# One accumulated output product per recurrent step, in a hybrid GLA / RWKV-7 backbone on one Trainium2 core

## What was changed

The two output products go to one region of PSUM in bank 5. A product of one row of zeros with 256 or 128 columns of constants opens the region (`start=True`), both output products accumulate onto it, and ScalarE copies the sum to SBUF once, after the second product. VectorE's add and the semaphores of the first copy are gone. TensorE waits for that copy before the next step's row of zeros and, after step 3, before a product of the next pair's inverse, which also uses bank 5.

```diff
+            ZERO = area(ARENA - T - P, P)
 ...
 # steps_act
                     act.activation(ZV[h, 0, x:x + w], lanes_of(SOLVED_BANK, w, h), ACT.Copy, scale=-1.0).then_inc(s_sw, 1)
-                    act.wait_ge(s_oz, c * 4 + (s + 1))
-                    act.wait_ge(s_sv, c * 4 + (s + 1))
-                    act.activation(OS[:, x:x + w], lanes_of(SOLVED_BANK, w, slice(0, P), 256), ACT.Copy).then_inc(s_ozc, 1)
+                    act.wait_ge(s_out, c * 4 + (s + 1))
+                    if s == 0 and c:
+                        act.wait_ge(s_osum, c)
+                    act.activation(OS[:, x:x + w], lanes_of(OUT_BANK, w, slice(0, P)), ACT.Copy).then_inc(s_os, 1)
                     if s == 1 and j is not None:
                         act.wait_ge(s_op, j)
                         inputs_act(act, j)
 ...
 # steps_dve
-                    dve.wait_ge(s_out, c * 4 + (s + 1))
-                    dve.wait_ge(s_ozc, c * 4 + (s + 1))
-                    dve_o(dve.tensor_tensor(OS[:, x:x + w], OS[:, x:x + w], lanes_of(SOLVED_BANK, w, slice(0, P)), ALU.add))
-                    dve.sem_inc(s_os, 1)
                     if nx is not None and s == 1:
                         blocks_dve(dve, nx, 1)
 
             @block.vector
             def _(dve):
+                dve.memset(ZERO, 0.0).then_inc(s_zero, 1)
 ...
 # steps_pe
                     if s:
                         pe.wait_ge(s_os, c * 4 + s)
+                    else:
+                        pe.wait_ge(s_inv, c * NINV + NINV)
+                    pe.matmul(bank(OUT_BANK, CH * len(lanes_at(s))), ZERO[0:1, :], C[0:1, 0:CH * len(lanes_at(s))],
+                              start=True, stop=False)
                     for g, h, x, a, d, n in ln:
-                        mm = pe.matmul(bank(SOLVED_BANK, CH, 256 + CH * a)[h], ZV[:, g, x], RM[:, g, d, n], start=True, stop=True)
-                    mm.then_inc(s_oz, 1)
+                        pe.matmul(bank(OUT_BANK, CH, CH * a)[h], ZV[:, g, x], RM[:, g, d, n], start=False, stop=False)
 ...
-                    pe.wait_ge(s_ozc, c * 4 + (s + 1))
                     if s == 0:
                         pe.wait_ge(s_m1, c + 1)
                     for g, h, x, a, d, n in ln:
-                        mm = pe.matmul(bank(SOLVED_BANK, CH, CH * a)[h], ZV[h, g, x], m1[h, d, n], start=True, stop=True)
+                        mm = pe.matmul(bank(OUT_BANK, CH, CH * a)[h], ZV[h, g, x], m1[h, d, n], start=False,
+                                       stop=a == ln[-1][3])
                     mm.then_inc(s_out, 1)
 ...
                         if s == 3:
+                            pe.wait_ge(s_os, c * 4 + 4)
                             left_pe(pe, nx, 1, 1)
```

More of the change, by code:

```diff
@@ L2171, in build @@
         LEFT_BANKS, RIGHT_BANKS, SIDE = (4, 5), (4, 5), 6
-        STATE_BANK, SOLVED_BANK = 3, 7
+        STATE_BANK, SOLVED_BANK, OUT_BANK = 3, 7, 5
         LORA_BANKS, FIRST_BANKS, FIRST_SIDE = (3, 7, 3, 7), (3, 4, 5, 6), 0
@@ L2486, in build @@
          s_cc, s_inv, s_dt, s_ll, s_ls, s_lr, s_mk, s_bo, s_bon, s_rt, s_vr, s_kt, s_bk, s_rh, s_rhs, s_so, s_sv, s_sw, s_st,
-         s_zu, s_zd, s_oz, s_ozc, s_out, s_os, s_osum, s_mean, s_cen, s_osq, s_var2, s_vs, s_rstd, s_pd, s_po) = (
+         s_zu, s_zd, s_zero, s_out, s_os, s_osum, s_mean, s_cen, s_osq, s_var2, s_vs, s_rstd, s_pd, s_po) = (
             sem("rw_" + name) for name in (
@@ L2494, in build @@
                 "rhs_ready", "rhs_stored", "solved_ready", "solved_stored_by_dve",
-                "solved_stored_by_act", "step_state_ready", "state_updated", "state_decayed", "step_out_of_state_ready",
-                "step_out_of_state_stored", "step_out_ready", "step_out_stored", "out_sum_ready", "out_mean_ready",
+                "solved_stored_by_act", "step_state_ready", "state_updated", "state_decayed", "zero_row_cleared", "step_out_ready", "step_out_stored", "out_sum_ready", "out_mean_ready",
                 "out_centred", "out_squares_ready", "out_square_sums_ready", "out_logs_ready", "out_scale_ready",
@@ L2906, in steps_pe @@
             def steps_pe(pe, c, nx, j):
+                if c == 0:
+                    pe.wait_ge(s_zero, 1)
                 pe.wait_ge(s_si[c % 2], c // 2 * 32 + 32)
```

## What the kernel has to compute

```python
def rwkv_scan(r, w, k, v, kk, a, s0):
    def step(s, inp):
        r_t, w_t, k_t, v_t, kk_t, a_t = inp
        sa = jnp.einsum('bhvk,bhk->bhv', s, -kk_t)
        s = s * w_t[:, :, None, :] + sa[..., None] * (kk_t * a_t)[:, :, None, :] + v_t[..., None] * k_t[:, :, None, :]
        return s, jnp.einsum('bhvk,bhk->bhv', s, r_t)
    ...
```

## The kernel as it stood

| | before |
|---|---|
| median of 3 runs | 1512.42 us |
| the profiled execution's own time | 1510.55 us |
| its span in the profile | 1508.8 us |
| mean granted TensorE clock | 0.983 |
| TensorE busy, 760 to 1040 us | 248.5 of 280 us |
| ScalarE busy, 760 to 1040 us | 191.9 us |
| VectorE busy, 760 to 1040 us | 183.7 us |

### One profiled run, no edit

One profiled execution on the slowest core, in us unless ns is written; L12 is line 12 of the kernel. 1 busy time (PEld: TensorE's weight loads), 2 busy tenths in 40 slices (PEclk: granted clock), 3 DMA queues, 4 the chain that ended last, 5 costly groups with the idle time before them and its releaser, 6 DMA issues. The chain is left out here.

```text
span 1508.8 us, 41386 instructions
## 1 busy us (share of the span) xinstructions
PE 1397.9 (93%) x17800; PEld 891.5 (59%) x17800; DVE 555.5 (37%) x1405; ACT 515.2 (34%) x1162; POOL 332.2 (22%) x360
## 2 busy tenths in 40 slices
PE   6999999989999998999989888998989899999996
PEld 3655765645555554555567777777755655555553
DVE  2053222622111114713146666667624411211126
ACT  3254331322111111311356676776422211211112
POOL 0045200100000001300255776766310200000012
PEclk9999999999999999999999999999999999999998
DMA  9637552999999998332100000000035799999991
GB/s 392 270 119 287 213 207 88 377 366 389 379 373 368 381 377 353 141 140 102 38 4 6 7 6 5 7 5 6 7 142 208 293 364 372 375 366 379 377 398 53
DMA packets 54613, 329.63 MB, mean 218 GB/s; under 512 B 6742, under 2 KB 10326, under 8 KB 19288
## 3 DMA queue, kind: packets, MB, share of 16 engines
q1 hardware_dynamic: 45008, 294.77, 50.4%
q0 software_dynamic: 5248, 19.01, 3.3%
q10 hardware_dynamic: 4232, 14.04, 2.4%
HBM read 305.62 MB, written 22.16 MB: 217 GB/s over the span
## 5 line engine op out<-in xcount | busy, mean ns | idle before, releaser
L1679 PE MATMUL ps<-ring,arena 128*64 128x256 f32 x2048 | 242.2, 384 | 6.0 <-ACT arena L1794 4.9
L1679 PEld LDWEIGHTS ps<-ring,arena 128*64 128x64 f32 x2048 | 141.8, 137 | 96.2 <-issue 35.1
L1689 PE MATMUL ps<-ring,arena 128*32 128x128 f32 x4096 | 131.8, 275 | 0.0
L1883 DVE TENSOR_TENSOR arena<-arena,ps 64x256 f32<-64x256 f32 (+1 forms) x128 | 40.6, 358 | 246.0 <-ACT arena L1800 246.0
L1715 PE MATMUL ps<-ring,arena 128*64 128x512 f32 x512 | 129.8, 605 | 0.0
L1799 ACT ACTIVATE arena<-ps 64x256 f32<-64x256 f32 x64 | 24.2, 378 | 307.1 <-PE ps L1679 307.1
L1933 POOL DMA_INDIRECT arena<-moe_rows,arena x12 | 11.4, 953 | 521.3 <-DMA moe_rows<-arena 518.3
L1689 PEld LDWEIGHTS ps<-ring,arena 128*32 128x32 f32 x4096 | 106.0, 110 | 25.9 <-issue 24.6
L1807 ACT ACTIVATE arena<-ps 32x256 f32<-32x256 f32 x128 | 47.9, 374 | 160.3 <-PE ps L1715 159.2
L1898 DVE COPY arena<-ps 64x512 f32<-64x512 f32 x64 | 44.0, 688 | 108.9 <-PE ps L1715 108.2
L1721 PE MATMUL ps<-ring,arena 128*32 128x256 f32 x1024 | 71.3, 388 | 0.0
(11 more groups left out here) (371 smaller groups left out, 2487.3 us busy)
## 6 DMA issues: line engine op xcount, KB each, us to landing
ring<-wstream SPq DMA_DIRECT2D x270, 1024.0 KB, 7.6
moe_rows<-arena ACTq DMA_DIRECT2D x28, 384.0 KB, 7.1
arena<-moe_tokens POOLq DMA_DIRECT2D x12, 512.0 KB, 6.6
arena<-wfirst SPq DMA_DIRECT2D x3, 1024.0 KB, 17.5
moe_rows<-arena ACTq DMA_DIRECT2D x4, 512.0 KB
XT<-xT SPq DMA_DIRECT2D x2, 768.0 KB, 5.3
consts<-cst SPq DMA_DIRECT2D x1, 1488.0 KB, 23.3
yT<-HT SPq DMA_DIRECT2D x3, 384.0 KB, 3.2
```

What stands on the lines that cost most here:

```text
L1679: mm = pe.matmul(bank(h, 256)[HD * x:HD * x + HD], TOKE[:, k, 0:MANY], w[:, kk, x, :], start=k == 0, stop=k == KC - 1)
L1689: mm = pe.matmul(bank(2 + h, P)[FEW * x:FEW * x + FEW], TOKE[:, k, MANY:CAP], w[:, kk, x // 2, x % 2 * P:x % 2 * P + P], start=k == 0, sto ...
L1883: hid = dve.tensor_tensor(x, x, bank(b, GU - 256 if b > 1 else 256)[HD:P], ALU.mult)
```

## A guess before measuring

The prediction took no engine alone as the bound, but lateness in the ring of hand-overs between TensorE, VectorE and ScalarE. About +0.4 us in each of six pairs, near zero elsewhere, made +2.5 us: 1515 us, range 1506 to 1525 us.

## Timing with the edit

The kernel needs nearly the same time, 0.43% more.

| | before | after |
|---|---|---|
| median of 20 runs | 1511.93 us | 1517.24 us (1511.12 to 1525.12) |
| ratio after / before | | 1.0043 (95% interval 1.0031 to 1.0055) |
| the profiled execution's own time | 1510.55 us | 1517.13 us |
| its span in the profile | 1508.8 us | 1515.3 us |
| mean granted TensorE clock | 0.983 | 0.981 |

The kernel is slower by 0.43%: 5.3 us between the medians, 6.5 us by the ratio. The first view of the kernel after is its groups by line, 760 to 1040 us (busy, mean | idle before, releasers).

The account below looks back on a forecast made before the run.

Parts of the forecast that it names:

- The products with zeros cost 0.25 us in step 1 and 0.1 us in step 3: On TensorE between right-hand side and solve: the added product puts about 0.25 us on the ring in step 1, 0.1 in step 3.
- the ring: In the recurrent core, a step's hand-overs between TensorE, VectorE and ScalarE; who is late in it was said to count.
- That step 0 hides its product: In step 0, which waits for ScalarE, the product with zeros was to add little.
- VectorE's add stood ahead of the copy in step 2, worth 0.42 us, and the gain is lost: In step 2 on VectorE: removing the add ahead of the right-hand side's copy gains 0.42 us, which later delays use up.
- Step 2's decays end later, and the state product starts about 0.4 us later: Behind ScalarE's moved activations: decays end near 895.9 instead of 894.7 us; state product 0.1 us later, about 0.4 with step 1's delay.
- In step 3 only 0.1 us is added: In step 3, between right-hand side and solve: the product with zeros adds 0.1 us.
- After step 3 the new wait and the lost one cancel: After step 3 on TensorE: the added wait and the removed wait for the first copy were to balance.
- The pairs without those activations lose near nothing: In pairs without ScalarE's activations for a later pair: a loss near zero, against about 0.4 us in the six others.
- The sum, +2.5 us: Over the kernel: about +0.4 us in each of six pairs, near zero in the others, giving 1515 us.
- The rival that gave 1506 us: In 8 pairs: ScalarE's delay stays hidden, gains of 0.42 and 0.4 us count, about 0.8 us each; no chance of its own.

## Afterwards

### Why the prediction went the right way and was too small

**The measured cause.** The loss comes from two costs, and each of them alone makes the kernel before slower. By the ratios the larger are the products with zeros, though the intervals overlap: put alone into the kernel before they give a ratio of 1.0055 (1.0032 to 1.0078). The other is ScalarE's order, as the output copy now waits for the second product and stands ahead of four activations for a later pair: holding these back alone in the kernel before gives 1.0031 (1.0010 to 1.0051). The changed kernel stands at 1.0043 (1.0031 to 1.0055), and with both costs out at 0.9976 (0.9954 to 0.9998). In the core's pairs the order weighs more: a pair of heads takes 41.72 us before and 43.08 us after, 42.12 us with the activations ahead of the copy and 42.42 us without the products with zeros.

**Step by step.**

- *The products with zeros cost 0.25 us in step 1 and 0.1 us in step 3: too small in step 1, too large in step 3.* The forecast took the 0.81 us of a 128x384 product and put 0.45 us for 256 columns and 0.25 us for 128; by columns alone it would have been 0.54 and 0.27 us. From the 0.45 us it took the 0.20 us for which TensorE had idled ahead of the solve. In the trace after, TensorE's next weight load follows 0.63 us behind that of the product with zeros in step 1 (885.52 to 886.15 us). That load itself starts 0.61 us behind the one of the right-hand side's product (884.91 us), where the first output product's had started 0.46 us behind it (888.65 to 889.11 us), so what the idle time saved had been lost ahead of it. From the copy of the right-hand side to the store of the solution, step 1 takes 1.85 us instead of 1.21 us: 0.64 us came onto the ring. This is the term that was mis-sized. In step 3 that stretch is 1.25 us with the products with zeros alone in the kernel before, and 1.27 us without them: they cost nothing there. That step 0 hides its product held: the copy of step 1 comes at 5.62 us in both kernels.
- *VectorE's add stood ahead of the copy in step 2, worth 0.42 us, and the gain is lost: held.* The gain was 0.57 us, from step 1's store to step 2's copy, and step 1's 0.64 us used it up.
- *Step 2's decays end later, and the state product starts about 0.4 us later: held.* It starts 12.62 us behind the copy of step 0 before and 13.09 us after, 0.47 us later. The parts were other than forecast: with the activations ahead of the copy it still starts at 12.84 us, so ScalarE's order gives 0.25 us of it, where the forecast had 0.1 us.
- *In step 3 only 0.1 us is added: failed.* Copy to store grew by 0.78 us, from 1.27 to 2.05 us. The forecast followed the two activations of step 1 to the decays, but not the two of step 2 to the engine that waits for them. GpSimd's product of the key factors starts when they end; it now runs from 895.53 to 896.64 us, and VectorE's multiplication, which starts at 895.81 us, ends at 896.85 us: 1.04 us instead of 0.36 us, and the store of the solution stands behind it. With GpSimd held until that store and nothing else moved, the multiplication took 0.36 us and the pair 42.38 us. The other 0.1 us is there with both costs out, too (1.37 us).
- *After step 3 the new wait and the lost one cancel: held.* From step 3's store to the next pair's first copy it is 26.12 us before and 26.22 us after.
- *The pairs without those activations lose near nothing: failed, and the products with zeros are what they lose.* The seventh pair took 42.54 us instead of 41.32 us, and 41.77 us with only the products with zeros taken out of the changed kernel; in all three the clock stood at 1.2 GHz for some 6.8 us of it. The last pair took 14.95 us instead of 12.74 us from its first copy to its last store, and 12.83 us without the products. About 1 us of this comes at the high clock: with the activations ahead of the copy the granted clock stayed at 1.00 until behind the last store (1106.55 us), and the pair took 13.73 us. The rest came where the clock was low: in the changed kernel it is 0.50 from 1106 us on, ahead of the copy of step 3 at 1107.82 us. From 1100 to 1120 us the mean granted clock is 0.74 after and 0.91 before; the kernel before with products with zeros alone shows 0.74 as well, the changed kernel without them 0.91.
- *The sum, +2.5 us.* Undisturbed, six pairs of 1.36 us alone make 8.2 us. The medians show 5.3 us, the ratio 4.7 to 8.3 us. That 1517.24 us lies so near to the forecast 1515 us is in part luck: the pairs lost over three times the sum.

The rival that gave 1506 us, in which the delays stay hidden and the gains count, was to win 6.4 us. The kernel with both costs out comes to half of that, 1506.98 us beside 1510.13 us. There, too, most of the gain of VectorE's add went into a meeting with GpSimd: 41.33 us in the first pair, without one, and some 41.7 us in the others.

**What stays open.** The two spans differ by 6.5 us: the core starts 5.37 us earlier after (its first copy at 793.89 and 799.26 us, though the work ahead of it is the same; the eight profiles scatter from 793.9 to 805.6 us), the seven periods add 7.27 us, the last pair 2.21 us, and the part behind it 2.4 us. Two of the first six periods before hold a stretch at 1.2 GHz (42.80 and 42.73 us instead of 41.7 us) and none of those after, so the undisturbed loss is over 9 us in the seven. Why the medians show less than the pairs and the end of the core together, one profile for each kernel cannot tell. Nor does the time follow the pairs in two runs: with the activations ahead of the copy the six pairs win 5.8 us, with GpSimd held 4.2 us, and the ratios, 1.0042 and 1.0044, stay where the change had them. It was not tried either why the clock stays low for longer at the end of the core in the kernels with products with zeros: TensorE was not less busy ahead of it (4.63 of the 6 us up to 1104 us after, 4.17 us before).

### What to carry to other kernels

When an instruction moves later in one engine's order, follow each instruction behind it to every engine that waits for it, and look for what these will then run beside: here the activations that moved cost most through a GpSimd product that nobody waited for at once. A product that only opens an accumulation is priced at its place in the order by the gap between the weight loads around it, not by its columns alone. The Trainium skill's page "PSUM — Partial Sum Buffer", section "PSUM: the matmul accumulator", states that groups on disjoint columns may share a bank when only the first product issued in that bank and quadrant of 32 partitions carries the start flag. By that the row of zeros might be spared; no run here shows it.

### What the runs showed of the hardware

In these traces a VectorE addition or multiplication with two inputs from SBUF that starts while a GpSimd product runs does not end until that product has ended. It showed in three places, each time with VectorE's end 0.21 us behind GpSimd's: in the changed kernel the multiplication ended at 896.85 us behind a product that ended at 896.64 us; with the activations held back in the kernel before, an addition ended at 906.65 us behind 906.44 us; with both costs out, an addition ended at 893.05 us behind 892.84 us. Alone these instructions take 0.32 to 0.37 us. VectorE's masked stores of the inverse, which read one of their inputs from PSUM, have a mean of 549 and 550 ns in the two kernels, and none of them stretches beside GpSimd. It works the other way too: held until VectorE's store, the GpSimd product took 1.17 us instead of 1.00 us, beside a VectorE addition that had started 0.05 us ahead of it.

The Trainium skill's page "SBUF — State Buffer", section "SBUF: two separate sides", states that VectorE and GpSimd share a pair of SBUF ports as an exclusive lock, which a VectorE instruction with two SBUF inputs takes as well against a GpSimd instruction that reads SBUF, and that the later one waits for the whole instruction. The ends above agree with it. In the other direction GpSimd grew by 0.17 us, less than the 0.31 us for which the addition ran on, so a full wait is not shown there.
